# Two-block fp32 layer on one core: partial products reordered, a store, splits and a delta-rule stage rearranged

**Profiler page.** The page is one execution under the profiler, slowest core; times in us unless marked ns, Lnnn a source line. Parts: engine busy times, 40 slices in busy tenths (PEclk is TensorE's granted clock), DMA queues, the critical chain, the costliest instruction groups (busy, mean ns, idle before and its releaser), DMA issues.

```text
span 889.4 us, 16716 instructions
## 1 busy us (share of the span) xinstructions
PE 868.6 (98%) x7298; PEld 801.8 (90%) x7298; DVE 622.7 (70%) x761; ACT 486.8 (55%) x584; POOL 43.4 (5%) x66
## 2 busy tenths in 40 slices
PE   9999999998999999999999999999999999999997
PEld 8998899998988899999979788999989999999976
DVE  6889476698858774559878898896566555455455
ACT  5657713657537653457767654757545443443344
POOL 6000060000000000000000000121000000000000
PEclk9999999999999999999999999999999999999999
DMA  8956210423307976469985455353455665655611
GB/s 245 301 175 207 79 51 3 143 96 132 117 1 283 375 288 217 164 238 355 369 265 190 142 162 171 95 189 102 138 189 192 226 197 189 189 175 186 204 52 47
DMA packets 89449, 158.85 MB, mean 179 GB/s; under 512 B 7464, under 2 KB 61216, under 8 KB 85408
## 3 DMA queue, kind: packets, MB, share of 16 engines
q1 hardware_dynamic: 88144, 154.90, 51.7%
q10 hardware_dynamic: 1232, 2.88, 0.9%
HBM read 155.67 MB, written 2.10 MB: 177 GB/s over the span
## 4 chain that ended last, share of the span: by engine, by line
PE 84%; DVE 7%; ACT 3%; SPq 2%; DMA 2%; issue 1%; POOL 0%; DVEq 0%; ACTq 0%; POOLq 0%
PE ps L1087 10%; PE ps L1090 10%; PE ps L1089 10%; PE ps L1142 8%; PE ps L1143 8%; PE ps L1144 8%; PE ps L1600 4%; PE ps L1601 4%; PE ps L1602 4%; DVE w_lo L1908 3%; PE ps L1355 3%; PE ps L1690 2%; PE ps L1692 2%; PE ps L1691 2%; ACT w_hi L568 2%
## 5 line engine op out<-in xcount | busy, mean ns | idle before, releaser
L1908 DVE TENSOR_TENSOR w_lo<-raw,w_hi 128x2048 fp32r<-128x2048 f32 (+2 forms) x148 | 334.1, 2262 | 139.8 <-ACT w_hi L568 138.5
L568 ACT ACTIVATE w_hi<-raw 128x2048 fp32r<-128x2048 f32 (+2 forms) x148 | 277.7, 1880 | 87.5 <-PE ps L1144 30.7
L1087 PE MATMUL ps<-h_hi,w_hi 128*128 128x256 f32 x720 | 206.1, 286 | 2.0 <-DVE h_lo L1918 1.5
L1089 PE MATMUL ps<-h_lo,w_hi 128*128 128x256 f32 x720 | 203.7, 283 | 0.0
L1090 PE MATMUL ps<-h_hi,w_lo 128*128 128x256 f32 x720 | 203.6, 283 | 0.0
L1087 PEld LDWEIGHTS ps<-h_hi,w_hi 128*128 128x128 f32 x720 | 138.0, 192 | 4.7 <-issue 3.2
L1089 PEld LDWEIGHTS ps<-h_lo,w_hi 128*128 128x128 f32 x720 | 138.1, 192 | 0.3
L1090 PEld LDWEIGHTS ps<-h_hi,w_lo 128*128 128x128 f32 x720 | 138.0, 192 | 0.0
L1142 PE MATMUL ps<-w_hi,h_hi 128*128 128x512 f32 (+1 forms) x240 | 94.3, 393 | 0.1
L1600 PE MATMUL ps<-w_hi,arena_rounded 128*128 128x256 f32 x320 | 91.3, 285 | 2.5 <-DVE w_lo L1908 2.4
L1143 PE MATMUL ps<-w_lo,h_hi 128*128 128x512 f32 (+1 forms) x240 | 92.7, 386 | 0.0
(11 more groups left out here) (471 smaller groups left out, 1385.9 us busy)
## 6 DMA issues: line engine op xcount, KB each, us to landing
raw<-in_w_in SPq DMA_DIRECT2D x35, 1024.0 KB, 5.5
raw<-in_w_exp_up SPq DMA_DIRECT2D x16, 1024.0 KB, 5.1
raw<-in_w_exp_down SPq DMA_DIRECT2D x16, 1024.0 KB, 5.0
raw<-in_w_exp_gate SPq DMA_DIRECT2D x15, 1024.0 KB, 5.8
raw<-in_w_ffn_gate SPq DMA_DIRECT2D x11, 1024.0 KB, 5.3
raw<-in_w_ffn_up SPq DMA_DIRECT2D x11, 1024.0 KB, 5.5
raw<-in_w_ffn_down SPq DMA_DIRECT2D x11, 1024.0 KB, 4.9
raw<-in_w_out SPq DMA_DIRECT2D x8, 1024.0 KB, 5.0
```

The lines of the kernel that those rows point to most:

```text
L568: act.activation(w_hi[:, j % SPL, 0:kt * n], raw[:, j % RAW, 0:kt * n], ACT.Copy).then_inc(w_high, 1)
L1087: pe.matmul(o, hi[:, k, cols], a_hi[:, k, :], start=(k == 0 and (whole or c == 0)), stop=False)
L1089: pe.matmul(o, hi[:, k, cols], a_lo[:, k, :], start=False, stop=False)
L1908: dve.tensor_tensor(w_lo[:, j % SPL, 0:kt * n], raw[:, j % RAW, 0:kt * n], w_hi[:, j % SPL, 0:kt * n].bitcast(F32), sub).then_inc(w_ready, 1)
```

**Starting point.**

| what | value |
|---|---|
| median of 3 runs | 890.57 us |
| profiled execution | 891.15 us, span 889.4 us |
| TensorE (PE) busy | 868.6 us, 98% |
| VectorE (DVE) busy | 622.7 us, 70% |
| ScalarE (ACT) busy | 486.8 us, 55% |
| GpSimd (POOL) busy | 43.4 us, 5% |
| granted TensorE clock | 0.999 |
| delta rule, 95 to 163 us: PE busy | 17.64 of 20, 28.97 of 30, 16.95 of 18 us |
| first experts, 285 to 315 us | PE busy 27.86 us, DMA busy 0.99 at 368 GB/s |
| last experts, 400 to 454 us | PE busy 54.00 us, DMA busy 0.97 at 356 GB/s |
| end of the dense product, 850 to 870 us | PE busy 18.26 us |

**Task.**

```python
# first block
o_a = gated_delta_rule(aq, ak, av, g, beta)              # 8 heads, chunks of 64
o_a = rmsnorm(o_a, a_norm_g) * silu(a_z)
o_b = dsa_attention(rope(bq), rope(bk), bv, rope(iq), rope(ik), iw)
x = x + (gate_a * (o_a @ w_proj_a) + gate_b * (o_b @ w_proj_b)) @ w_out
x = x + hier_moe(rmsnorm(x, norm2_g), ...)               # 4 groups of 4 experts, width 256
x = rmsnorm(x, final_norm_g)
# second block
x = x + (gate_a * (y_a @ w_branch_a) + gate_b * (y_b @ w_branch_b)) @ w_out
x = x + (silu(hf @ w_ffn_gate) * (hf @ w_ffn_up)) @ w_ffn_down   # hidden width 2816
x = x + sigmoid(hp @ w_ple_gate) * (p @ w_ple_proj)
```

**Change tried.**

- `weights_still`, `weights_move` and `tokens_still` issue the two products with `w_hi` first, behind `w_high`, and the product with `w_lo` in a second pass, behind `w_ready`. With `turn` given, the pass that comes second is instead that of the activations' low half.
- Delta rule: the mask of level 1 is made by VectorE, not GpSimd; the decay's exponentials come ahead of SiLU of z, which moves between two levels, and of a split; the first values are solved once the first tile's inverse is ready; the new values' banks are swapped; part of the rotation moves between two state updates; the tile of bank 1 is turned last, so that only it waits for the last output.
- The store of `projected` is issued at expert 15 instead of expert 1, and the wait for it moves behind the first operations of the second block.
- At the end of the dense gated product VectorE adds to x before it makes the low halves of the following chunks.

```diff
+        RO_ORDER = (0, 2, 3, 4, 5, 1)
@@ -533,8 +534,8 @@
                 pool.tensor_copy(lvl_c[rows_c], lvl[rows_c, 0:len(C_LEVELS), rows_c]).then_inc(s_const, 1)
 
             pool.wait_ge(s_const, N_CONST)
-            pool.wait_ge(s_inv0, 2)
-            for n in range(1, len(C_LEVELS)):
+            pool.wait_ge(s_at, 2)
+            for n in range(2, len(C_LEVELS)):
                 for t in range(NT):
                     if n >= 3:
                         pool.wait_ge(s_prod_ps, 2 * (n - 3) + t + 1)
@@ -622,6 +623,7 @@
                 squares(2, 1)
                 high(2, gain_mix, (2, 3))
                 ahead(HGQF[0])
+                act.wait_ge(s_out, 16)
                 for c in range(2):
                     cols = slice(512 * c, 512 * c + 512)
                     act.wait_ge(s_xg, c + 1)
@@ -742,12 +744,11 @@
                     return q_dec_t[:, j - 6].rearrange("p a b -> p (a b)")
                 return (q_t, k_t, kb_t)[j // 2][j % 2].rearrange("p a b -> p (a b)")
             turned(head_tile, 8, lambda j: j % 6, s_heads_ps, s_heads)
-            act.activation(z_tok[:, :, Z_Z:Z_Z + 512], z_tok[:, :, Z_Z:Z_Z + 512],
-                           ACT.Silu).then_inc(s_zs, 1)
-            ahead(GATE[0])
+            act.activation(primed, ones[:, 0:1], ACT.Exp)
             for t in range(NT):
                 act.wait_ge(s_dps, t + 1)
                 act.activation(dec[:, t].rearrange("p a b -> p (a b)"), bank(t), ACT.Exp).then_inc(s_dexp, 1)
+            ahead(GATE[0])
             gate_out(GATE, 0, gate, s_gate_ev)
             for t in range(NT):
                 act.wait_ge(s_inv0_ps, t + 1)
@@ -758,13 +759,16 @@
                     if n >= 2:
                         act.wait_ge(s_dinv, 2 * (n - 2) + t + 1)
                     act.activation(prod[:, t].rearrange("p a b -> p (a b)"), bank(t), ACT.Copy).then_inc(s_prod, 1)
+                if n == 2:
+                    act.activation(z_tok[:, :, Z_Z:Z_Z + 512], z_tok[:, :, Z_Z:Z_Z + 512],
+                                   ACT.Silu).then_inc(s_zs, 1)
             gate_out(GATE, 1, gate, s_gate_ev)
 
             def new_values_in(c):
 
                 t, rows_c = at_chunk(c)
                 act.wait_ge(s_v_ps, c + 1)
-                act.activation(v_new[rows_c, t, :], bank((0, 5, 6, 5)[c])[rows_c, :], ACT.Copy).then_inc(s_v, 1)
+                act.activation(v_new[rows_c, t, :], bank((0, 6, 5, 6)[c])[rows_c, :], ACT.Copy).then_inc(s_v, 1)
 
             def delta_out_in(c):
 
@@ -790,8 +794,8 @@
                                    ACT.Copy).then_inc(s_ohi, 1)
 
 
-            for j in range(6):
-                act.wait_ge(s_ro_ps, j + 1)
+            for i, j in enumerate(RO_ORDER):
+                act.wait_ge(s_ro_ps, i + 1)
                 n = 2 if j < 5 else 1
                 act.activation(ro_t[:, 2 * j:2 * j + n, :], split3(bank(j), 2)[:, 0:n, :],
                                ACT.Copy).then_inc(s_ro, 1)
@@ -936,7 +940,7 @@
                     ahead(EXP[s][1])
                     if s:
                         ahead(EXP[s - 1][2])
-                    if s == 1:
+                    if s == N_EXP - 1:
                         act.wait_ge(s_plg, 4)
                         act.dma_start(out[0].rearrange("(t p) d -> p t d", p=P), projected).then_inc(s_out, 16)
                     if s == 2 * PER_GROUP + 1:
@@ -965,7 +969,6 @@
 
             routing()
             sparse_experts()
-            act.wait_ge(s_out, 16)
 
 
             final_and_mix()
@@ -1072,23 +1075,47 @@
                 _, kt, n = chunks[i]
                 return [w[:, i % SPL, 0:kt * n].rearrange("p (k n) -> p k n", k=kt) for w in (w_hi, w_lo)]
 
+            def chunk_high(i):
+
+                pe.wait_ge(w_high, i + 1)
+                _, kt, n = chunks[i]
+                return [w[:, i % SPL, 0:kt * n].rearrange("p (k n) -> p k n", k=kt) for w in (w_hi, w_lo)]
+
             def weights_still(i, outs, a_hi, a_lo, turn=None, ks=None, first=0, last=True):
 
 
-                hi, lo = chunk(i)
+                hi, lo = chunk_high(i)
                 kt = chunks[i][1]
                 whole = ks is None
                 ks = range(kt) if whole else ks
-                for c, o in enumerate(outs):
-                    cols = slice(P * (first + c), P * (first + c) + P)
+                cols = [slice(P * (first + c), P * (first + c) + P) for c in range(len(outs))]
+
+                def begins(c, k):
+                    return k == 0 and c % 2 == 0
+
+                def ends(c, k):
+                    return k == kt - 1 and (c % 2 == 1 or c == len(outs) - 1)
+
+                if turn is None:
+                    for c, o in enumerate(outs):
+                        for k in ks:
+                            pe.matmul(o, hi[:, k, cols[c]], a_hi[:, k, :], start=begins(c, k), stop=False)
+                            pe.matmul(o, hi[:, k, cols[c]], a_lo[:, k, :], start=False, stop=False)
+                    pe.wait_ge(w_ready, i + 1)
+                    for c, o in enumerate(outs):
+                        for k in ks:
+                            last_mm = pe.matmul(o, lo[:, k, cols[c]], a_hi[:, k, :], start=False, stop=ends(c, k))
+                else:
+                    pe.wait_ge(w_ready, i + 1)
                     for k in ks:
-                        if turn is not None and c == 0:
-                            wait_h(turn, k)
-                        pe.matmul(o, hi[:, k, cols], a_hi[:, k, :],
-                                  start=(k == 0 and (whole or c == 0)), stop=False)
-                        pe.matmul(o, hi[:, k, cols], a_lo[:, k, :], start=False, stop=False)
-                        last_mm = pe.matmul(o, lo[:, k, cols], a_hi[:, k, :], start=False,
-                                            stop=(k == kt - 1 and (whole or c == len(outs) - 1)))
+                        pe.wait_ge(s_hhi, 8 * (turn - (turn > 1)) + k + 1)
+                        for c, o in enumerate(outs):
+                            pe.matmul(o, hi[:, k, cols[c]], a_hi[:, k, :], start=begins(c, k), stop=False)
+                            pe.matmul(o, lo[:, k, cols[c]], a_hi[:, k, :], start=False, stop=False)
+                    for k in ks:
+                        wait_h(turn, k)
+                        for c, o in enumerate(outs):
+                            last_mm = pe.matmul(o, hi[:, k, cols[c]], a_lo[:, k, :], start=False, stop=ends(c, k))
                 if last and ks[-1] == kt - 1:
                     last_mm.then_inc(w_used, 1)
 
@@ -1131,17 +1158,21 @@
 
             def weights_move(i, outs, a_hi, a_lo, first, end, turn=None, k0=0, sig=None):
 
-                hi, lo = chunk(i)
+                hi, lo = chunk_high(i)
                 kt, n = chunks[i][1:]
+                at = {(t, c): (slice(P * t, P * t + P), slice(512 * c, min(n, 512 * c + 512))) for t, c in outs}
                 for (t, c), o in outs.items():
-                    tok = slice(P * t, P * t + P)
-                    cols = slice(512 * c, min(n, 512 * c + 512))
+                    tok, cols = at[t, c]
                     for k in range(kt):
                         if turn is not None and t == 0:
                             wait_h(turn, k0 + k)
                         pe.matmul(o, a_hi[:, k, tok], hi[:, k, cols], start=(first and k == 0), stop=False)
-                        pe.matmul(o, a_hi[:, k, tok], lo[:, k, cols], start=False, stop=False)
-                        last_mm = pe.matmul(o, a_lo[:, k, tok], hi[:, k, cols], start=False,
+                        pe.matmul(o, a_lo[:, k, tok], hi[:, k, cols], start=False, stop=False)
+                pe.wait_ge(w_ready, i + 1)
+                for (t, c), o in outs.items():
+                    tok, cols = at[t, c]
+                    for k in range(kt):
+                        last_mm = pe.matmul(o, a_hi[:, k, tok], lo[:, k, cols], start=False,
                                             stop=(end and k == kt - 1))
                 return last_mm if sig is False else last_mm.then_inc(w_used if sig is None else sig, 1)
 
@@ -1362,7 +1393,10 @@
 
             for n in range(1, len(C_LEVELS)):
                 for t in range(NT):
-                    pe.wait_ge(s_lev, 2 * (n - 1) + t + 1)
+                    if n == 1:
+                        pe.wait_ge(s_inv0, t + 3)
+                    else:
+                        pe.wait_ge(s_lev, 2 * (n - 2) + t + 1)
                     if n == 1:
                         pe.wait_ge(s_inv0_ev, t + 1)
                     else:
@@ -1382,14 +1416,14 @@
                                  lambda rows_c, h: prod[rows_c, t, h, :]).then_inc(s_dinvd, 1)
                     of_heads(bank(4 + t), t, prod,
                              lambda rows_c, h: inv_t[rows_c, t, h, :]).then_inc(s_dinv, 1)
-            pe.wait_ge(s_inv, 2 * (len(C_LEVELS) - 1))
+            pe.wait_ge(s_inv, 2 * (len(C_LEVELS) - 1) - 1)
 
             def solved_values(*cs):
 
                 for h in range(HEADS):
```

(35 more changed lines are left out.)

**After the run.** New time over old: 0.9879, so faster.

The changed kernel takes 879.64 us, median of 4 runs (879.51 to 880.65), against 890.59 us (890.29 to 890.91) before: a ratio of 0.9879, with a 95% interval of 0.9862 to 0.9897, or 10.95 us less. The profiled execution took 879.58 us with a span of 877.9 us, which is 11.5 us shorter than that of before.

What follows compares the result with a forecast made beforehand. TensorE, busy 868.6 of 889.4 us, was taken to bound the kernel, leaving about 20.8 us idle to win. Terms 3.6 (product order) + 1.4 (x additions) + 3.0 (delta rule) + 0.4 (store) = 8.4 us gave 882.2 us, range 879.5 to 886.0.

Steps and rivals of the forecast that it cites:

- What bounds the kernel: Whole kernel: TensorE is busy 868.6 of 889.4 us, so only its idle time, about 20.8 us, can be won.
- The delta rule: Delta-rule stage: four TensorE waits of 1.2, 1.1, 0.9 and 0.8 us are addressed; 3.0 of 4.0 us counted.
- The discount: Delta rule: 3.0 of 4.0 us counted, since displaced SiLU and rope between state updates may make new short waits.
- Both products by w_hi first: Expert, dense and first-half products: work while VectorE still subtracts; about 4.4 us of waits, 3.6 counted.
- its three rows: Waits of expert products (2.4 us) and dense products (1.5 us) for w_lo, and first-half product (1.5 us) for h_lo.
- an untouched 0.5: One w_lo wait of 0.5 us, placed in the first chunk, which the change was said not to address.
- The wait for h_lo behind the experts: First-half product behind a transposition: waits 1.5 us for h_lo, and would then need only h_hi.
- The largest row of w_lo waits, 2.4 us: Expert products: wait 2.4 us for w_lo; with both w_hi products first they have work while VectorE subtracts.
- The store: Projection's store leaves the early experts' stretch, DMA 99% busy, and takes away the 0.5 us o_lo wait: 0.4 us.
- The additions to x: Additions no longer behind two splits: 1.4 of the transposition's 1.6 us wait back, displaced splits covered by the hi pass.
- The way to the other side, 893 us: Store among last experts (DMA 97%) delays next block's first chunks; with late rope TensorE waits longer; slower 0.03.

**Why the prediction was right in direction and range, and too cautious in size.**

The main cause of the 10.95 us: TensorE, which had been busy 98% of the time with matmuls that the change leaves as they are, lost most of its short waits, in three groups. With the delta rule's old order put back alone the kernel took 884.62 us, 4.98 us more than 879.64. With the dense products in one pass and the additions to x again behind the splits it took 883.94 us, 4.30 us more. With the expert products in one pass and the store at expert 1 it took 881.74 us, 2.10 us more. The sum is 11.4 us. Each is sure only to about 1 us: in the traces, one execution each, the three lie 4.8, 3.1 and 2.3 us behind by their spans, 10.2 of the 11.5 us between the spans of before and after, so that some 1 us of the whole is not tied to a part.

The forecast was 8.4 us less, 882.2 us, in a range from 879.5 to 886.0 us; the 879.64 us lie just inside its lower end. That they lie inside is in part luck: a term that gave nothing and one that was too large were made up for by two that gave more than was forecast.

- **What bounds the kernel.** Said: only TensorE's idle time can be won. Right: matmuls and their spacing stayed, and the listed waits fell from 15.4 to 5.9 us in all.

- **The delta rule, forecast at 3.0 of 4.0 us: the term that fell short most.** It measured 4.98 us. The discount was for new short waits behind the displaced SiLU and the displaced rotation, and none arose: SiLU with its table load ran from 117.65 to 120.0 us in a gap of ScalarE that left 2.75 us over, and the rotation held VectorE's next state update up until 147.14 us, which was early enough for TensorE to go on without a wait. Also, the four listed waits of 4.0 us understate the stage: the starts of the instructions behind it moved ahead by 4.7 us. The list has two more waits of 0.2 us there; the rest may lie in its modelled matmul ends, which is not shown.

- **Both products by w_hi first, forecast at 3.6 us from waits for w_lo and h_lo.** The forecast counted 4.4 us of waits; its three rows, 2.4, 1.5 and 1.5 us less an untouched 0.5, make 4.9. For the dense products the mechanism was right: in the two runs with them in one pass TensorE's instructions lay 2.1 and 2.5 us behind by the last root rows of the dense gated product, before the additions to x come in. But the wait of 0.5 us that was put in the first chunk and called untouched belonged to a later chunk of the convolution's product, and its place gained 0.6 us. The wait for h_lo behind the experts gave 1.1 us. The wait of 1.05 us for w_lo in the projection of the delta rule's output gave nothing: TensorE got to the second half of the softmax earlier and waited 1.26 us there for VectorE, and the kernel after is 5.3 us ahead on either side of that stage.

- **The expert products in two passes.** The largest row of w_lo waits, 2.4 us, was credited to this. Wrong: with these products in one pass alone the kernel took 879.70 us, as long as with two. The largest wait came from a late chunk, and the store among the first experts made it late: with the store back alone it was 880.99 us, with both back 881.74 us. Two passes hide a late w_lo, but then TensorE waits for o_lo, which stands behind that w_lo in VectorE's queue (1.67 us in the trace with the store back).

- **The store, forecast at 0.4 us: it would leave the first experts' stretch to the weights, and a wait of 0.5 us for o_lo would go.** The first half was right, and worth more: 1.35 us alone, 2.04 us where the experts have one pass (881.74 - 879.70). The second half came out otherwise: the wait for o_lo left its place at 313.67 us, but one of 0.5 us came up at the first expert, and it is gone only with the expert products in one pass.

- **The additions to x, forecast at 1.4 us, with the displaced splits covered by the w_hi pass.** The mechanism was right, the size too large: by the starts of the same TensorE instructions the place gained 0.8 us, and 0.34 us of a new wait for w_lo is left. That the w_hi pass has to cover the splits showed without it: with the dense products in one pass and the additions still moved the kernel took 888.72 us, TensorE waited 4.31 us there and then ran 5 us at half its clock; with the splits ahead of the additions again it took 883.94 us.

- **The way to the other side, 893 us, by a store that delays the next block's first chunks.** It didn't happen: at expert 15 the store landed in 7.4 us, and the lead of 8.6 us over the kernel before at the fourth expert was still 8.6 us when the experts' outputs were spread.

**What to carry to other kernels.**

When an engine is 98% busy with work that can't shrink, list its waits and ask of each which queue really ends it: a wait for a split that is late because its load is late needs the load moved, not another order of products. Ordering products by the operand that is ready first removes such waits where the producer is late, and it also allows the producer to be reordered: here the additions to x went ahead of 4.5 us of splits with 0.34 us of wait left, where one pass left 4.31 us. Undo such parts together as well as singly, because a part that costs nothing alone may cover another (two passes for the experts: nothing alone, 0.75 us with the store at its old place), and a part may turn into a loss without the one that covers it.

**What the runs showed of the hardware that was not expected.**

- A wait of 4.31 us on TensorE, in the run with the dense products in one pass, cost more than itself. While it lasted the granted clock fell from 1.00 to 0.50 in the stretches of 1 us, which is from 2.4 to 1.2 GHz; matmuls of 512 columns then started 0.43 us apart instead of 0.23, until the clock was granted in full again at about 862 us, 5.5 us after work began. About 13 matmuls at 0.20 us more each are some 2.5 us, and by starts the place cost 6.2 us. The Trainium skill, "TensorE: Matmul & The Clock Gate", section "What's actually happening", says that a gate on the array's clock opens or halves by how busy TensorE has been recently; by that rule a long wait is paid again behind it, and the trace agrees, with 0.50 behind the wait of 4.31 us. The wait of 1.6 us in the kernel before shows 1.00 in all stretches around it in the one trace taken.
- The kernel before varied more than the kernel after: beside the experiments it took 890.09 to 893.03 us. Three of these 18 executions, with a mean granted clock of 0.995, took 892.7 to 892.8 us, and those with 1.000 took 890.1 to 891.0 us; the slowest shows 0.999, so that the clock isn't all of it. The four of the kernel after lie at 0.999 or 1.000 and within 1.2 us. Where in those executions the clock fell is not shown, since they left no trace.
- A table load of ScalarE took 1.28 us in the kernel before, and the next function began 1.30 us after the load did. The Trainium skill, "ScalarE: Activation LUTs", section "What ACT_TABLE_LOAD costs", gives 1283 ns for the load, which agrees, and a drain of about 1.38 us beside it, which this trace does not show: ScalarE's instruction ahead ended at 98.43 us, the load began at 98.45 us and the next function at 99.75 us.
